# Loads at the start of a hybrid decoder block: x and the small columns go to ScalarE's queue, and weight grain 0 is loaded whole

## The chip, the cores and the metric

The kernel runs as one program on the 8 cores of one Trainium2 chip. Each core computes 64 of the 512 tokens, and no core sends anything to another. The metric is the device time of the slowest core in microseconds (us). Of three timed executions of the kernel before the median is 259.92 us (259.53 to 272.45).

## The reference

One layer over x (1 x 512 x 1024, float32), with D_FF = 2816:

```
for l in range(DEPTH):                                    # DEPTH = 1
    x = x + 0.5 * swiglu(rmsnorm(x, ffn1_norm[l]), ffn1_w_gate[l], ffn1_w_up[l], ffn1_w_down[l])
    p = rmsnorm(x, mix_norm[l]) @ w_in[l]
    y_a = gmlp_mixer(p[..., :512], p[..., 512:1024], ...)   # gelu, norm per head, causal 128x128 mix per head
    y_b = pool_mixer(p[..., 1024:], ...)                    # causal means over windows of 2, 4, 8, 16 tokens
    x = x + jnp.concatenate([y_a, y_b], axis=-1) @ w_out[l]
    x = x + 0.5 * swiglu(rmsnorm(x, ffn2_norm[l]), ffn2_w_gate[l], ffn2_w_up[l], ffn2_w_down[l])
return rmsnorm(x, final_norm)
# swiglu(h) = (silu(h @ w_gate) * (h @ w_up)) @ w_down
```

## The kernel before

Every core needs all the weights. The host packs them into `in_stream`, 76 grains of 1 MB (128 partitions x 2048 floats, so 8 KB a partition), in the order in which they are used: 22 grains of gate and up of the first FFN, 11 of its down projection, 6 of the mixer's input projection (v, z, u), 4 of the output projection, 22 of gate and up of the second FFN, 11 of its down projection. `w_raw` is a ring of 19 slots (`RING`) in SBUF, one grain to a slot.

All DMAs are issued by SyncE (SP), one after the other, in `load` and the lines around it (L217 to L250). From grain 19 on `load(n)` first waits until TensorE has used grain n-19 (`w_used`, counted up by the last matmul of each grain); then it issues one DMA of 1 MB (L223). A grain in `PIECED` (grain 0 and the last) is loaded as 4 DMAs of 256 KB (512 floats a partition, L226), each with a semaphore of its own, `piece_loaded[n, i]`. Grains 20 and up are issued behind the mixer's small tensors (L235 to L242).

The input of a core is `x_win`: 128 tokens, transposed, 8 blocks k of 128 channels by 128 tokens (512 KB). It comes in two halves (blocks 0 to 3, then 4 to 7; `x_loaded[0]`, `x_loaded[1]`). `cols` holds 32 columns of gains (128 partitions x 128 bytes). In SP's order they stand so: half 0 of x, `cols`, piece 0 of grain 0, half 1 of x, pieces 1 to 3 of grain 0, grain 1 and on.

At the start VectorE waits for `cols` and a half of x and makes `xm[k] = x_win[k] * gain[k]`, one instruction a block (L522, reached from the loop over KD). ScalarE warms up the table of Silu (`warm_up`, L459) and then squares each half of x (L463). TensorE's `gate_up(b)` (L289) uses one grain: 8 blocks for gate, 8 for up. For b = 0 each matmul of gate waits for its `xm[k]`, and every fourth block for its piece of grain 0 (in `arrived`). Behind `gate_up(0)` come the 8 sums of squares (L267). Each float32 matmul shows twice in the trace, so `gate_up` has 32 rows a grain.

Nothing else is reordered by a scheduler: each engine runs the order that is written. At the end, `down_own` (L345) uses the last 11 grains; then come x3, its norm, and two stores of the output (L248).

Of the kernel before, what the change touches and what calls it, by code (L numbers as in the profile page):

```python
# [30 lines left out]
PIECES = 4  # L31
# [3 lines left out]
MIXER_LOADS = 20  # L35
# [24 lines left out]
N_GRAINS = len(STREAM)  # L60
LAST = N_GRAINS - 1
AT = {what: n for n, what in enumerate(STREAM)}
PIECED = {0, LAST}


def build_block(nc: bass.Bass, x_t, stream, columns, pool_count, pool_w, spatial_w, spatial_bias, final_gain, out):
    with ExitStack() as ctx:  # L67
        def sb(name, shape, dt=F32):
            return ctx.enter_context(nc.sbuf_tensor(name, shape, dt))

        def sem(name):
            return ctx.enter_context(nc.semaphore(name))
# [4 lines left out]
        x_win = sb("x_win", [P, KD, P])  # L77
# [16 lines left out]
        cols = sb("cols", [P, N_COLS])  # L94
# [41 lines left out]
        x_loaded = [sem(f"x_loaded{h}") for h in range(2)]  # L136
        cols_loaded = sem("cols_loaded")
# [5 lines left out]
        w_loaded = [sem(f"w_loaded{s}") for s in range(RING)]  # L143
        piece_loaded = {(n, i): sem(f"piece_loaded{n}_{i}") for n in PIECED for i in range(PIECES)}
        half_set = sem("half_set")
# [48 lines left out]
        def used(*what):  # L194
            return w_used, AT[what] + 1
# [5 lines left out]
        def wide_used(c):  # L201

            return used("gate_up", 1, min(4 * c + 3, FB - 1))
# [7 lines left out]
        def piece(i):  # L211
            return slice(i * BANK, (i + 1) * BANK)

        half = KD // 2
        block = ctx.enter_context(nc.Block())

        @block.sync  # L217
        def _(sp):
            def load(n, pieces=range(PIECES)):
                if n >= RING:  # L220
                    sp.wait_ge(w_used, n - RING + 1)
                if n not in PIECED:
                    sp.dma_start(w_raw[:, n % RING, :], stream[n]).then_inc(w_loaded[n % RING], 16)  # L223
                    return
                for i in pieces:
                    sp.dma_start(w_raw[:, n % RING, piece(i)], stream[n, :, piece(i)]).then_inc(piece_loaded[n, i], 16)  # L226

            sp.dma_start(x_win[:, 0:half, :], x_t[:, 0:half, :]).then_inc(x_loaded[0], 16)
            sp.dma_start(cols[:, :], columns).then_inc(cols_loaded, 16)
            load(0, range(1))  # L230
            sp.dma_start(x_win[:, half:, :], x_t[:, half:, :]).then_inc(x_loaded[1], 16)
            load(0, range(1, PIECES))
            for n in range(1, MIXER_LOADS):
                load(n)
            sp.dma_start(counts[:, :, :], pool_count).then_inc(counts_loaded, 16)  # L235
            sp.dma_start(w_pool[:, :], pool_w).then_inc(pool_loaded, 16)
            sp.dma_start(w_spatial[:, :], spatial_w).then_inc(spatial_loaded, 16)
            for e in range(2):
                sp.dma_start(bias_bc[e * HEAD_DIM:(e + 1) * HEAD_DIM, :, :],
                             spatial_bias[e:e + 1, :, :].to_broadcast([HEAD_DIM, PAIRS, OWN])).then_inc(  # L240
                    bias_loaded[e], 16)
            sp.dma_start(gain_row[:, :], final_gain).then_inc(gain_loaded, 16)  # L242
            for n in range(MIXER_LOADS, N_GRAINS):
                load(n)
            for h in range(2):
                sp.wait_ge(out_ready[h], 1)
                cut = slice(h * 2 * P, (h + 1) * 2 * P)
                sp.dma_start(out[:, cut], x_gained[:, cut]).then_inc(out_stored[h], 16)  # L248
            for h in range(2):
                sp.wait_ge(out_stored[h], 16)  # L250

        @block.tensor
        def _(pe):
            HALVES = (slice(0, OWN), slice(OWN, P))

            def arrived(n, i):

                if n in PIECED:
                    if i % 4 == 0:
                        pe.wait_ge(piece_loaded[n, i // 4], 16)  # L260
                elif i == 0:
                    pe.wait_ge(w_loaded[n % RING],
                               16 * sum(m % RING == n % RING and m not in PIECED for m in range(n + 1)))

# [191 lines left out]
        @block.scalar  # L456
        def _(act):
            def warm_up(at, function):
                nc.scalar.activation(warm[:, at:at + 1], minus_half[:, 0:1], function)  # L459

            def squares(cut, n):

                nc.scalar.activation(square[:, cut, :], x_win[:, cut, :], ACT.Square).then_inc(squared, n)  # L463

            def square_own(at):
                nc.scalar.activation(square[:, 0:half, :].rearrange("p k t -> p (k t)"), x_own[:, :], ACT.Square,
                                     accum_out=sums[:, at:at + 1]).then_inc(squared, 1)

            act.wait_ge(half_set, 1)
            warm_up(0, ACT.Silu)  # L470
            for h in range(2):
                act.wait_ge(x_loaded[h], 16)
                squares(slice(h * half, (h + 1) * half), half)
            for g in range(CHUNKS):
                act.wait_ge(gate_ready, g + 1)
                if g >= 2:
                    act.wait_ge(hidden_ready, g - 1)
                nc.scalar.activation(silu[:, g % 2, :], gate[:, g % 2, :], ACT.Silu).then_inc(silu_ready, 1)  # L478
            for j in range(KD):
                act.wait_ge(xnew_ready, j + 1)  # L480
                squares(slice(j, j + 1), 1)
            warm_up(1, ACT.Gelu_apprx_tanh)
            act.wait_ge(*used("v", 1))
            act.wait_ge(r_ready, 2)
            nc.scalar.activation(v_gelu, ps[:, V_BANK, :], ACT.Gelu_apprx_tanh,
                                 scale=r[:, 1:2]).then_inc(vgelu_ready, 1)
            act.wait_ge(vgelu_ready, 1)
            nc.scalar.activation(v_square, v_gelu, ACT.Square).then_inc(vsquare_ready, 1)
            act.wait_ge(*used("u", 1))
            act.wait_ge(rdup_ready, 1)  # L490
            nc.scalar.activation(u_gelu, ps[:, U_BANK, 0:2 * P], ACT.Gelu_apprx_tanh,
                                 scale=r_dup[:, 0:1]).then_inc(ugelu_ready, 1)
            warm_up(2, ACT.Silu)
            act.wait_ge(x2_ready, 1)
            square_own(0)
            act.wait_ge(r_ready, 3)
            for c, (_, width) in enumerate(WIDE):
                act.wait_ge(*wide_used(c))
                if c >= 2:
                    act.wait_ge(hown_ready, c - 1)  # L500
                nc.scalar.activation(gated[OWN:, c % 2, 0:width], ps[0:OWN, GU_BANK[c % 2], 0:width], ACT.Silu,  # L501
                                     scale=r[0:OWN, 2:3]).then_inc(silu_ready, 1)
            act.wait_ge(x3_ready, 1)
            square_own(1)
            act.wait_ge(gained_ready, 1)
            act.wait_ge(r_ready, 4)
            nc.scalar.activation(x_gained[:, 2 * P:], gated[:, 0, 2 * P:], ACT.Copy,
                                 scale=r[:, 3:4]).then_inc(out_ready[1], 1)
# [280 lines left out]
```

## Time and profile before

| | |
|---|---|
| median of 3 timed executions | 259.92 us |
| profiled execution, its own time | 259.85 us |
| its span (first to last instruction of the slowest core, core 0) | 258.1 us |
| spans of cores 0 to 7 | 258.1, 257.7, 256.9, 255.6, 255.5, 254.2, 254.1, 258.1 us |
| granted clock of TensorE, cores 0 to 7 | 0.934, 0.931, 0.988, 0.998, 0.995, 0.994, 0.986, 0.998 |
| TensorE (PE) busy on core 0 | 230.8 us, 89% |
| DMA packets and bytes of core 0 | 13139 packets, 81.51 MB, mean 316 GB/s |
| DVE, ACT, POOL busy | 36.1, 20.4, 5.8 us |

The page divides the span into 40 slices of 6.45 us. A digit is a busy share in tenths; the DMA row is the share of the core's 16 DMA engines that were busy, and GB/s is what they moved. "SPq" is SyncE's queue of DMA issues: its rows give the time that SyncE spent on issuing, not the transfer. "To landing" is the time from the issue of a DMA until its last byte has arrived. GB/s times us is KB (150 GB/s over 10 us is 1.50 MB).

### The profile page before, as it was taken

Reading aid. Unit: us, or ns where it says so; the run is one execution under the profiler, and the core shown is the slowest. Engines: PE = TensorE matmul, PEld = TensorE weight load, DVE = VectorE, ACT = ScalarE, POOL = GpSimd, SP = SyncE. Lnnn points to the kernel's source line nnn. Section 1 sums busy time; section 2 is a strip of 40 time slices with the busy share of each in tenths; the row PEclk is TensorE's granted clock in tenths of the full one; section 3 lists DMA queues with packets and bytes.
Section 4 is the critical chain, followed back from the end, with each engine's and each line's share of the span. In section 5 each row is a group of like instructions: output and inputs, shape, how many; then the busy total and the mean of one; then the engine's idle time right before and its main releaser. Section 6 shows DMA issues by size and latency. Waiting matters only on the chain.

```text
span 258.1 us, 3543 instructions; the slowest of 8 cores (254.1 to 258.1 us)
## 1 busy us (share of the span) xinstructions
PE 230.8 (89%) x1592; PEld 167.9 (65%) x1592; DVE 36.1 (14%) x97; ACT 20.4 (8%) x41; POOL 5.8 (2%) x15
## 2 busy tenths in 40 slices
PE   0699999999999999999999999799999777777891
PEld 0699999999999998999984975233332224211220
DVE  1101111110011112211120251201110101100002
ACT  3000000000000000000012120101110100000001
POOL 1010000000010000000000200000000000000000
PEclk9999999999999999999999999988888888888887
DMA  4999999999999999999999999999999999999921
GB/s 82 347 319 314 343 345 343 336 334 333 329 313 345 325 343 345 349 336 325 319 334 342 345 343 347 349 345 333 340 358 338 344 317 321 343 340 340 295 92 41
DMA packets 13139, 81.51 MB, mean 316 GB/s; under 512 B 1602, under 2 KB 2114, under 8 KB 3652
## 3 DMA queue, kind: packets, MB, share of 16 engines
q1 hardware_dynamic: 13124, 81.29, 93.7%
q8 instruction: 12, 0.20, 0.4%
q14 instruction: 3, 0.02, 0.1%
HBM read 81.02 MB, written 0.26 MB: 315 GB/s over the span
## 4 chain that ended last, share of the span: by engine, by line
PE 63%; issue 31%; DMA 3%; DVE 1%; SPq 0%; POOLq 0%; POOL 0%; ACT 0%; ACTq 0%
PE ps L289 32%; PE ps L302 16%; PE ps L312 7%; PE ps L388 3%; DMA w_raw<-in_stream 3%; PE ps L371 3%; PE ps L267 1%; PE ps L432 0%; PE ps L362 0%; PE ps L401 0%; DVE x_own L656 0%; DVE xm L513 0%; PE ps L436 0%; PE ps L409 0%; POOLq L67 0%
## 5 line engine op out<-in xcount | busy, mean ns | idle before, releaser
L289 PE MATMUL ps<-xm,w_raw 128*128 128x128 f32 x704 | 81.8, 280 | 8.9 <-DMA w_raw<-in_stream 8.9
L289 PEld LDWEIGHTS ps<-xm,w_raw 128*128 128x128 f32 x704 | 81.4, 197 | 8.9 <-issue 8.9
L312 PE MATMUL ps<-w_raw,xm 128*64 128x512 f32 (+1 forms) x224 | 51.1, 610 | 5.3 <-DMA w_raw<-in_stream 4.5
L302 PE MATMUL ps<-hidden,w_raw 128*128 128x128 f32 x352 | 41.1, 277 | 0.0
L302 PEld LDWEIGHTS ps<-hidden,w_raw 128*128 128x128 f32 x352 | 39.9, 192 | 0.8 <-issue 0.8
L312 PEld LDWEIGHTS ps<-w_raw,xm 128*64 128x64 f32 x224 | 16.9, 150 | 34.0 <-issue 22.2
L345 PE MATMUL ps<-w_raw,hidden 128*64 128x512 f32 x88 | 25.4, 707 | 6.5 <-DMA w_raw<-in_stream 6.1
L345 PEld LDWEIGHTS ps<-w_raw,hidden 128*64 128x64 f32 x88 | 7.0, 153 | 23.0 <-issue 22.4
L513 DVE TENSOR_TENSOR gated<-ps,r_wide 128x256 f32<-128x256 f32 x11 | 4.7, 425 | 57.8 <-PE ps L289 57.7
L478 ACT ACTIVATE gated<-gated 128x256 f32<-128x256 f32 x11 | 4.6, 417 | 78.4 <-DVE gated L513 78.4
L513 DVE TENSOR_TENSOR h_own<-ps,gated 64x512 f32<-64x512 f32 (+1 forms) x6 | 3.9, 648 | 40.1 <-ACT gated L501 40.1
L501 ACT ACTIVATE gated<-ps,r 64x512 f32<-64x512 f32 (+1 forms) x6 | 3.9, 646 | 51.1 <-PE ps L312 41.6
L312 PE MATMUL ps<-w_raw,y_t 128*64 128x512 f32 x32 | 7.7, 597 | 0.0
L463 ACT ACTIVATE square<-x_win 128x128 f32<-128x128 f32 (+1 forms) x10 | 3.7, 374 | 46.2 <-DVE x_win L516 39.5
L388 PE MATMUL ps<-xm,w_raw 128*128 128x80 f32 x64 | 7.4, 276 | 0.0
L371 PE MATMUL ps<-w_raw,xm 128*128 128x512 f32 x16 | 7.3, 602 | 0.0
L388 PEld LDWEIGHTS ps<-xm,w_raw 128*128 128x128 f32 x64 | 7.2, 192 | 0.0
L564 DVE SCALAR_TENSOR_TENSOR scratch<-ps,r_wide 128x128 f32<-128x128 f32 x8 | 2.3, 292 | 33.2 <-PE ps L302 33.2
L687 POOL TENSOR_TENSOR r<-means,minus_half 128x1 f32<-128x1 f32 x4 | 2.2, 552 | 187.2 <-DVE means L534 187.2
L582 DVE COPY hidden<-ps 128x256 f32<-128x256 f32 (+1 forms) x6 | 2.4, 403 | 23.8 <-PE ps L334 23.7
L334 PEld LDWEIGHTS ps<-ident,h_own 64*128 64x128 f32 x22 | 1.9, 147 | 5.4 <-issue 5.4
L513 DVE TENSOR_TENSOR hidden<-ps,gated 128x256 f32<-128x256 f32 x11 | 4.7, 425 | 5.3 <-ACT gated L478 5.3
(67 smaller groups left out, 60.4 us busy)
## 6 DMA issues: line engine op xcount, KB each, us to landing
w_raw<-in_stream SPq DMA_DIRECT2D x74, 1024.0 KB, 33.5
w_raw<-in_stream SPq DMA_DIRECT2D x8, 256.0 KB, 16.9
x_win<-in_x SPq DMA_DIRECT2D x2, 256.0 KB, 5.3
w_pool<-in_pool SPq DMA_DIRECT2D x1, 256.0 KB, 28.7
w_spatial<-in_spatial SPq DMA_DIRECT2D x1, 256.0 KB, 26.6
out_own<-x_gained SPq DMA_DIRECT2D x2, 128.0 KB, 1.9
counts<-in_count SPq DMA_DIRECT2D x1, 128.0 KB, 30.1
bias_bc<-in_bias SPq DMA_DIRECT2D x2, 64.0 KB, 24.2
```

Source lines behind the costliest of these rows:

```text
L267: last = nc.tensor.matmul(ps[:, SUM_BANK, 0:1], square[:, k, :], ones[:, 0:1], start=k == 0, stop=k == KD - 1)
L289: last = nc.tensor.matmul(ps[:, GU_BANK[g % 2], cut], block_of(n, KD * side + k), xm[:, k, :], start=k == 0, stop=k == KD - 1)
L302: last = nc.tensor.matmul(ps[:, DOWN_BANK[j % 2], 0:P], block_of(n, i % BLOCKS), hidden[:, b, :], start=b == 0, stop=b == FB - 1)
L312: made = nc.tensor.matmul(ps[rows, bank, 0:width], stat, span(n, lo + e * apart, width), start=first, stop=last)
L345: last = nc.tensor.matmul(ps[rows, OUT_BANK, :], hidden[:, b, 0:OWN], span(n, i * BANK, BANK), start=b == 0, stop=b == FB - 1)
L371: last = nc.tensor.matmul(ps[:, V_BANK, :], xm[:, k, :], span(n, i * BANK, BANK), start=k == 0, stop=k == KD - 1)
L388: last = nc.tensor.matmul(ps[:, Z_BANK, c * ZT:(c + 1) * ZT], block_of(n, i % BLOCKS), xm[:, k, P - ZT:], start=k == 0, stop=k == KD - 1)
L463: nc.scalar.activation(square[:, cut, :], x_win[:, cut, :], ACT.Square).then_inc(squared, n)
L478: nc.scalar.activation(silu[:, g % 2, :], gate[:, g % 2, :], ACT.Silu).then_inc(silu_ready, 1)
L501: nc.scalar.activation(gated[OWN:, c % 2, 0:width], ps[0:OWN, GU_BANK[c % 2], 0:width], ACT.Silu, scale=r[0:OWN, 2:3]).then_inc(silu_ready, 1)
L513: return nc.vector.tensor_tensor(dst, a, b, ALU.mult)
L582: nc.vector.tensor_copy(hidden[:, 4 * c:4 * c + n, 0:OWN], ps[:, TURN_BANK[c % 2], 0:n * OWN].rearrange("p (j t) -> p j t", t=OWN)).then_i ...
```

## The change

The DMAs of x and of `cols` leave SyncE and are issued by ScalarE, ahead of everything else that ScalarE does, in the order half 0 of x, `cols`, half 1 of x. SyncE begins with the weights at once. Grain 0 is no longer in pieces: it is one DMA of 1 MB on `w_loaded[0]`, and TensorE waits for the whole of it ahead of its first matmul. Buffers, bytes, the rest of the stream, the last grain in its 4 pieces and all arithmetic are as before.

```
-PIECED = {0, LAST}
+PIECED = {LAST}
...
-            sp.dma_start(x_win[:, 0:half, :], x_t[:, 0:half, :]).then_inc(x_loaded[0], 16)
-            sp.dma_start(cols[:, :], columns).then_inc(cols_loaded, 16)
-            load(0, range(1))
-            sp.dma_start(x_win[:, half:, :], x_t[:, half:, :]).then_inc(x_loaded[1], 16)
-            load(0, range(1, PIECES))
-            for n in range(1, MIXER_LOADS):
+            for n in range(MIXER_LOADS):
                 load(n)
...
+            for h in range(2):
+                act.dma_start(x_win[:, h * half:(h + 1) * half, :], x_t[:, h * half:(h + 1) * half, :]).then_inc(
+                    x_loaded[h], 16)
+                if h == 0:
+                    act.dma_start(cols[:, :], columns).then_inc(cols_loaded, 16)
             act.wait_ge(half_set, 1)
             warm_up(0, ACT.Silu)
```

SyncE's queue at the start of the program, before:

```order
L228 DMA x_win<-in_x 128x512
L229 DMA cols<-in_columns 128x32
L226 DMA w_raw<-in_stream 128x512
L231 DMA x_win<-in_x 128x512
L226 DMA w_raw<-in_stream 128x512 x3
L223 DMA w_raw<-in_stream 128x2048 x18
L223 DMA w_raw<-in_stream 128x2048 [waits w_used]
```

The same place after the change:

```order
L223 DMA w_raw<-in_stream 128x2048 x19
L223 DMA w_raw<-in_stream 128x2048 [waits w_used]
L230 DMA counts<-in_count 128x256
L231 DMA w_pool<-in_pool 128x512
L232 DMA w_spatial<-in_spatial 128x512
```

Seven DMAs ahead of grain 1 have become one.

ScalarE at the start of the program, the difference (- before, + after; the line numbers move by 5):

```order
-L456 UNCONDITIONAL_BRANCH [waits barrier_Pool_Activation_PE_DVE_SP_release]
-L459 ACT_TABLE_LOAD
-L459 ACTIVATE warm<-minus_half 128x1 [waits half_set]
-L463 ACTIVATE square<-x_win 128x512 [waits x_loaded0]
-L463 ACTIVATE square<-x_win 128x512 [waits x_loaded1]
+L451 UNCONDITIONAL_BRANCH [waits barrier_Pool_Activation_PE_DVE_SP_release]
+L465 DMA x_win<-in_x 128x512
+L468 DMA cols<-in_columns 128x32
+L465 DMA x_win<-in_x 128x512
+L454 ACT_TABLE_LOAD
+L454 ACTIVATE warm<-minus_half 128x1 [waits half_set]
+L458 ACTIVATE square<-x_win 128x512 [waits x_loaded0]
```

Three DMA issues now stand ahead of the table load.

TensorE at the start of the program, before, up to the second grain:

```order
L289 MATMUL ps<-xm,w_raw 128x128 [waits xm_ready,piece_loaded0_0,ones_set]
L289 MATMUL ps<-xm,w_raw 128x128 [waits xm_ready] x3
L289 MATMUL ps<-xm,w_raw 128x128 [waits xm_ready,piece_loaded0_1]
L289 MATMUL ps<-xm,w_raw 128x128 [waits xm_ready] x3
L289 MATMUL ps<-xm,w_raw 128x128 [waits piece_loaded0_2]
L289 MATMUL ps<-xm,w_raw 128x128 x3
L289 MATMUL ps<-xm,w_raw 128x128 [waits piece_loaded0_3]
```

And after the change:

```order
L284 MATMUL ps<-xm,w_raw 128x128 [waits xm_ready,w_loaded0,ones_set]
L284 MATMUL ps<-xm,w_raw 128x128 [waits xm_ready] x7
L284 MATMUL ps<-xm,w_raw 128x128 x8
L262 MATMUL ps<-ones,square 128x1 [waits squared] x8
L284 MATMUL ps<-xm,w_raw 128x128 [waits w_loaded1]
```

The four waits for a piece have become one wait for the grain; the waits for `xm` stay.

## Rows read from the trace of the kernel before

**Rows 1.** The page, busy tenths and GB/s in 40 slices.

```profile
PE   0699999999999999999999999799999777777891
PEclk9999999999999999999999999988888888888887
DMA  4999999999999999999999999999999999999921
GB/s 82 347 319 314 343 345 343 336 334 333 329 313 345 325 343 345 349 336 325 319 334 342 345 343 347 349 345 333 340 358 338 344 317 321 343 340 340 295 92 41
```

**Rows 2.** TensorE's waits on core 0, 165 us on: total, times, longest.

```profile
PE ps L345 <- DMA w_raw<-in_stream: 6.1, 8, 1.0
PE ps L312 <- DMA w_raw<-in_stream: 4.5, 5, 1.2
```

**Rows 3.** Stretches of core 0 (PE, PEld, DVE, ACT, POOL busy, clock, DMA, GB/s).

```profile
10.00:20.00 10.00, 10.00 (x73) 10.00 (x73) 0.86 (x5) 0.22 (x1) 1.13 (x3) 1.00 1.01 353
20.00:165.00 145.00, 144.00 (x1212) 132.51 (x1210) 24.95 (x69) 12.55 (x28) 2.87 (x3) 1.00 1.00 336
200.00:240.00 40.00, 30.38 (x132) 10.12 (x132) 3.09 (x6) 1.83 (x3) 0.00 (x0) 0.81 1.00 335
```

**Rows 4.** SyncE's grains issued from 56 us to 215 us.

```profile
L223 SPq DMA_DIRECT2D w_raw<-in_stream x55: 356/2753/6951, 56.8 to 214.1; - x55
...
DMA to landing us min/median/max: 21.8/33.5/37.4
```

**Rows 5.** The first 10 us of cores 0, 6 and 7, in that order.

```profile
0.00:10.00 10.00, 1.10 (x5) 1.13 (x6) 1.34 (x7) 2.52 (x4) 0.73 (x7) 1.00 0.63 150
...
0.00:10.00 10.00, 1.62 (x7) 1.65 (x8) 1.75 (x8) 2.74 (x4) 0.73 (x7) 1.00 0.74 212
...
0.00:10.00 10.00, 0.02 (x1) 0.05 (x1) 0.88 (x4) 2.12 (x3) 0.72 (x7) 1.00 0.58 92
```

**Rows 6.** Timeline of SyncE's queue, core 0, start and duration.

```profile
0.79 0.39 SPq L228 DMA_DIRECT2D x_win<-in_x  x1
1.23 0.42 SPq L229 DMA_DIRECT2D cols<-in_columns  x1
1.70 0.42 SPq L226 DMA_DIRECT2D w_raw<-in_stream  x1
2.17 0.43 SPq L231 DMA_DIRECT2D x_win<-in_x  x1
5.57 36.74 SPq L223 DMA_DIRECT2D w_raw<-in_stream  x19
```

**Rows 7.** The DMA engines of core 0 from 2 to 4, 4 to 6, 6 to 8, 8 to 10 us.

```profile
2.00:4.00 2.00, 0.00 (x0) 0.00 (x0) 0.00 (x0) 0.27 (x2) 0.00 (x0) 1.00 0.51 135
4.00:6.00 2.00, 0.00 (x0) 0.00 (x0) 0.87 (x4) 0.63 (x1) 0.00 (x0) 1.00 0.75 84
6.00:8.00 2.00, 0.00 (x0) 0.00 (x0) 0.00 (x0) 0.00 (x0) 0.00 (x0) 1.00 0.81 181
8.00:10.00 2.00, 1.10 (x5) 1.13 (x6) 0.47 (x3) 0.41 (x1) 0.00 (x0) 1.00 1.01 339
```

**Rows 8.** Timeline of ScalarE, VectorE and TensorE, core 0, start and duration.

```profile
0.78 1.28 ACT L459 ACT_TABLE_LOAD   x1 [0.78 <-PEq L782]
2.08 0.20 ACT L459 ACTIVATE warm<-minus_half 128x1 f32<-128x1 f32 x1
...
4.20 0.63 ACT L463 ACTIVATE square<-x_win 128x512 f32<-128x512 f32 x1 [1.92 <-DMA x_win<-in_x]
4.96 0.87 DVE L522 TENSOR_SCALAR xm<-x_win,cols 128x128 f32<-128x128 f32 x4 [4.96 <-DMA cols<-in_columns]
...
8.90 6.35 PE L289 MATMUL ps<-xm,w_raw 128*128 128x128 f32 x32 [8.90 <-DMA w_raw<-in_stream]
9.54 0.88 DVE L522 TENSOR_SCALAR xm<-x_win,cols 128x128 f32<-128x128 f32 x4 [3.71 <-DMA x_win<-in_x]
```

## The prediction

> **What bounds the kernel now.** First I read the page's slices [rows 1]. The DMA row stands at 9 from the second slice to the 38th, and GB/s at some 340: the 16 DMA engines stream weights without a break. TensorE reads 9 as well, until its digits fall to 7 behind two thirds of the span. So both look like the bound, and only the waits tell them apart. In TensorE's waits from 165 us on [rows 2] the two largest are for `w_raw` from `in_stream`: 6.1 us in 8 waits at L345 and 4.5 us in 5 at L312, 10.6 us together. Up to 165 us TensorE is busy practically all the time (10.00 of 10, then 144.00 of 145 us [rows 3]), and it is behind the stream, not ahead of it: a grain issued from 56 us on lands 21.8 to 37.4 us after its issue, the median 33.5 [rows 4]. At 337 GB/s a grain of 1.05 MB takes 3.1 us, so some 11 grains are always queued at the DMA engines. In the last 80 us TensorE catches up and waits grain by grain. What ends last is therefore the stream of weights, with a short tail behind its last byte. The end can move if the stream starts sooner, runs at another rate or is held up for want of free slots; TensorE has 10.6 us in hand on core 0, and that is with a clock of only 0.81 in the stretch of 200 to 240 us [rows 3], so that the cores with a clock near 1 (table of the profile before) have more.
>
> The start of the stream shows in the end. In the first 10 us core 0 moved 150 GB/s (1.50 MB), core 6 212 (2.12 MB) and core 7 92 (0.92 MB) [rows 5]. Their spans are 258.1, 254.1 and 258.1 us. From core 7 to core 6 that is 1.20 MB, which at 0.337 MB/us is 3.6 us, against 4.0 us between the spans. Core 0 doesn't fit as well (0.62 MB less than core 6 would be 1.8 us, and the spans differ by 4.0), so early bytes are one part of a core's span and not all.
>
> **The change part by part.**
>
> The bytes. None is added or removed, and the last grain keeps its pieces. The steady part of the stream stays: 0 us.
>
> SyncE's issues. Before, the issues of half 0 of x, `cols` and half 1 of x take 0.39, 0.42 and 0.43 us [rows 6], and grain 1 is issued at 5.57 us behind seven DMAs. Afterwards SyncE issues a whole grain first. Behind that, issuing is not what limits: 19 grains take 36.74 us to issue [rows 6], 1.9 us each, because the queue is full and SyncE is held back; time saved ahead of a held-back issuer is worth nothing by itself. It can count only in the first 8 us, where the queues are not yet full.
>
> The first bytes. From 2 to 4, 4 to 6 and 6 to 8 us core 0 moves 135, 84 and 181 GB/s at busy shares of 0.51, 0.75 and 0.81; from 8 us on it is 339 at 1.01 [rows 7]. That is 0.80 MB in 6 us, where the full rate would give 2.02. Between 2 and 4 us the engines stand half idle: a handful of small DMAs is issued one by one. Between 4 and 8 us they are busy and move little: single packets stick. The change puts 1 MB at the head of one queue and x on another, so the idle part should go, and a stuck packet of weights now carries 8 KB in place of 2 KB. I cannot see from this trace whether packets would stick just as long. The bounds: at the least nothing is gained, 0 us. At the most the full rate holds from 2 us on: 8 us x 0.337 = 2.70 MB, less the 1.50 MB of now, is 1.20 MB or 3.6 us. Core 6 shows what the same DMAs reach with a good start, 0.62 MB over core 0 or 1.8 us. From 8 to 10 us the weights still come in 2 KB rows, and yet at 339 GB/s; so size is not the whole cause, and part of the slow start will stay. I take two thirds of core 6's lead, 0.4 MB, which is 1.2 us.
>
> x behind the weights. The two halves and `cols` now share the DMA engines with whole grains. At the best they land as early as they do now or earlier. At the worst each of their rows lets a row of weights of 8 KB past. They have 3 x 128 rows, 24 for each of the 16 engines, and 24 rows of weights for each engine are 3 grains, 9.3 us. With 2 us until the first byte, 3.6 us lost to the slow start as now (0.80 in place of 2.02 MB) and 1.6 us for x's own 0.54 MB, half 1 lands at 16.5 us. Now `xm` 4 to 7 start at 9.54 us [rows 8], so TensorE is at most 7.0 us late. I expect it 1 to 4 us late: its first matmul also waits for the whole of grain 0 and not for a quarter, but at 8.90 us [rows 8] it starts late already. The price in the end is 0 us, because 7.0 is less than 10.6 us in hand; the cover is TensorE's waits for weights behind 165 us, and without it the cost would be the 1 to 7 us in full. What is late next is `w_used` and with it SyncE's issue of grain 19 and on. There the cover is the queue: a grain is issued 21.8 us at the least ahead of its landing [rows 4], and 21.8 - 7.0 leaves 14.8 us, so the DMA engines don't run dry.
>
> A rule speaks here. The Trainium skill (DMA: Bandwidth & Descriptors, Queues, rings and completion order) has each DMA engine go round its queues, draining a packet of several descriptors from one before it turns to the next. By that rule half 0 would pass in one turn and half 1 behind two grains, at some 13 us, and the sum would be the same as by my row-by-row bound. No row of this trace shows two queues sharing.
>
> ScalarE. Three issues stand ahead of the table load, 3 x some 0.42 us with gaps, 1.4 us. The table load of 1.28 us now starts at 0.78 us and the warm-up ends at 2.28 [rows 8]; then it would end at 3.7 us. The first squares start at 4.20 us, held by x. So this costs 0 us, and at most 1.4 us if x came at once; behind it wait only the sums of squares, and they stand behind all 32 rows of grain 0 on TensorE.
>
> The sum: the span of the profiled execution 258.1 - 1.2 = 256.9 us; around it lie 259.85 - 258.1 = 1.75 us, which gives 258.65; the median of the runs is 0.07 us over the profiled execution's time: **258.7 us**.
>
> **The rivals.**
>
> Nothing changes. The slow stretch may belong to the start itself (all cores fetch at once) and not to these DMAs. For it: the engines are busy at 0.75 to 0.81 and yet slow [rows 7], and no idle issuer explains that. Against it: cores differ by 1.20 MB with the same DMAs [rows 5], so the start is not fixed. Time: 259.9 us. The Trainium skill (DMA: Bandwidth & Descriptors, Issuing engines are not separate DMA queues) says that all queues run on the same DMA engines and that a second issuer saves issue time alone; by that rule too the time would be 259.9 us.
>
> The start runs at full rate. For it: 339 GB/s as soon as the queues are full [rows 7]. Time: 259.9 - 3.6 = 256.3 us, less than 2% faster, so that even this case doesn't reach a clear gain.
>
> The start gets worse. Whole grains from the first issue on all 8 cores may jam the reads more than small pieces do; nothing in the rows shows this but the spread of the cores. Core 7's start on core 0 would cost 1.50 - 0.92 = 0.58 MB or 1.7 us: 261.6 us.
>
> Slower for want of x. Place: TensorE's first matmuls, waiting for `xm`. SyncE's queue holds many grains, and if the DMA engines served it ahead of ScalarE's queue, half 1 of x would come behind some 8 grains: 2 + 3.6 + 8 x 3.1 = 30.4 us, TensorE 20.9 us late. It decides from 10.6 us of lateness on, that is when half 1 lands behind 20.1 us; from there each microsecond costs one. Time: 259.9 + 20.9 - 10.6 = 270.2 us. For it: the landing times of 33.5 us show how deep a queue gets [rows 4]. Against it: it needs the second queue to be starved, and not shared with. By the rule on turns named above its chance would be near nothing.
>
> **How the numbers follow.** A measurement of this kernel can tell about 2%, 5.2 us, from no change. Gain of 0.4 to 2.4 us (forecast, 258.7): 0.60. Nothing changes (259.5 to 260.3): 0.24. Full rate (down to 256.3): 0.06. Worse start (to some 262): 0.07. Starved x (270): 0.03. The forecast and no change hold 0.84 and reach from 257.5 to 260.3; the bound of the first bytes takes the low end to 256.3 and half of the worse start the high end to 261.2. Faster by over 2% would need 254.7 us, below the bound: 0.02 for what I have not seen. Slower: 0.03 for the starved x and 0.01 for a bad start. Same: 0.94.
>
> **What would show each step.** Right: more than 150 GB/s in the first 10 us of core 0, at some 190; the DMA row at 9 up to the same slice; waits of TensorE for `w_raw` behind 165 us smaller than 10.6 us by its lateness; landing times of 20 us and more from 56 us on. Half 1 of x should land between 9 and 16.5 us. Wrong: a TensorE without waits for weights at the end, a landing of x behind 20 us, a DMA digit under 9 in the middle, or a rate other than some 337 GB/s there. The last is the largest risk to the number, since 1% of the rate is 2.4 us, twice the gain that I forecast.

## The result, and the profile after

| | before | after |
|---|---|---|
| median of 8 timed executions each, taken in turn | 259.48 us | 258.04 us |
| lowest to highest | 258.52 to 272.45 | 257.06 to 284.51 |
| ratio to before, 95% interval | | 0.9934, [0.9909, 0.9959] |
| profiled execution, its time | 259.85 us | 258.13 us |
| its span; slowest core | 258.1 us; cores 0 and 7 | 256.4 us; core 2 |
| mean span of the 8 cores | 256.3 us | 255.0 us |

The change gains 0.66%, 1.7 us, with an interval of 1.1 to 2.4 us: real, and far below 2%. The ratio leaves out one execution before (272.45 us) and three after (278.86 to 284.51 us, in which two or four cores were granted a clock of 0.82 to 0.84).

The page of the changed kernel, slices of 6.41 us, which answer to [rows 1]:

```profile
PE   0059999999999999999999999979999999987791
PEclk9999999999999999999999999999888888888886
DMA  6999999999999999999999999999999999999921
GB/s 139 276 368 340 320 354 339 343 351 343 298 332 335 330 334 344 343 340 345 345 335 348 345 341 355 325 313 335 340 349 337 360 330 349 344 341 349 284 79 41
```

The DMA row still reads 9 to the same slice and the rate in the middle is the same. Only the ends differ: 139 in place of 82 GB/s in the first slice, and TensorE starts a slice later.

The stretches of core 2 (columns as in [rows 3]); they answer to [rows 5], [rows 7] and [rows 3]:

```profile
0.00:10.00 10.00, 0.00 (x0) 0.00 (x0) 0.00 (x0) 1.70 (x3) 0.73 (x7) 1.00 0.74 179
...
2.00:4.00 2.00, 0.00 (x0) 0.00 (x0) 0.00 (x0) 1.49 (x2) 0.00 (x0) 1.00 0.70 182
4.00:6.00 2.00, 0.00 (x0) 0.00 (x0) 0.00 (x0) 0.00 (x0) 0.00 (x0) 1.00 1.15 245
6.00:8.00 2.00, 0.00 (x0) 0.00 (x0) 0.00 (x0) 0.00 (x0) 0.00 (x0) 1.00 0.85 163
8.00:10.00 2.00, 0.00 (x0) 0.00 (x0) 0.00 (x0) 0.21 (x1) 0.00 (x0) 1.00 1.02 306
...
20.00:165.00 145.00, 145.00 (x1233) 136.23 (x1232) 24.52 (x69) 11.83 (x26) 3.99 (x6) 1.00 0.99 339
...
200.00:240.00 40.00, 37.10 (x162) 12.60 (x160) 3.09 (x6) 1.83 (x3) 0.00 (x0) 0.81 0.99 344
```

From 4 to 6 us the rate is 245 GB/s in place of 84 on core 0 before; on the mean of the eight cores it is 258 in place of 62. In the first 10 us the eight cores move 176, 209, 179, 216, 185, 222, 182 and 216 GB/s, where they moved 150, 128, 150, 125, 128, 158, 212 and 92: the mean is 198 in place of 143. From 10 to 20 us the mean is 342 in place of 357, so that by 20 us a core has moved 5.40 MB in place of 5.00. At 0.337 MB/us those 0.40 MB are 1.2 us, and the mean span is 1.3 us shorter. The busy share of the DMA engines from 2 to 4 us is hardly higher, 0.73 on the mean of the cores in place of 0.66.

The timeline of the same core at the start (start and duration), which answers to [rows 6, 8]:

```profile
0.78 0.41 ACTq L465 DMA_DIRECT2D x_win<-in_x  x1
0.79 22.64 SPq L223 DMA_DIRECT2D w_raw<-in_stream  x15
1.22 0.46 ACTq L468 DMA_DIRECT2D cols<-in_columns  x1
1.71 0.45 ACTq L465 DMA_DIRECT2D x_win<-in_x  x1
2.19 1.28 ACT L454 ACT_TABLE_LOAD   x1 [2.19 <-issue]
...
9.79 0.63 ACT L458 ACTIVATE square<-x_win 128x512 f32<-128x512 f32 x1 [6.09 <-DMA x_win<-in_x]
13.47 0.87 DVE L522 TENSOR_SCALAR xm<-x_win,cols 128x128 f32<-128x128 f32 x4 [13.47 <-DMA cols<-in_columns]
13.90 2.04 PE L284 MATMUL ps<-xm,w_raw 128*128 128x128 f32 x8 [13.90 <-DVE xm L522]
17.20 0.88 DVE L522 TENSOR_SCALAR xm<-x_win,cols 128x128 f32<-128x128 f32 x4 [2.85 <-DMA x_win<-in_x]
17.54 2.71 PE L284 MATMUL ps<-xm,w_raw 128*128 128x128 f32 x11 [1.59 <-DVE xm L522]
```

TensorE now starts at 13.90 us (8.90 before) and stops once more for half 1 of x. The three DMAs of ScalarE land at 9.7, 13.4 and 17.2 us, 3.7 us apart, though the one in the middle has 16 KB and the others 256 KB. What they have in common is 8 rows for each DMA engine, and 3.7 us is a grain of weights (8 rows of 8 KB for each engine, 3.1 us) and a little more. The sums of squares behind grain 0 begin at 21.8 us in place of 15.1 on core 0 before: by these two cores TensorE is 6.7 us late. Each core against itself it is 5.1 to 8.5 us late, 6.9 on the mean (21.8 against 15.0).

TensorE's waits for weights on core 2 behind 165 us, and the landing of the grains issued from 55 us on ([rows 2, 4]):

```profile
PE ps L340 <- DMA w_raw<-in_stream: 4.0, 5, 1.1
```

```profile
L223 SPq DMA_DIRECT2D w_raw<-in_stream x55: 327/2596/5583, 55.0 to 210.5; - x55
...
DMA to landing us min/median/max: 22.4/33.2/35.2
```

Of the 10.6 us of waits 4.0 are left; 6.7 went into the lateness, on a core with the clock at 0.81, as core 0 had before. On the six cores with a clock near 1 these waits are 11.9 to 14.1 us; before they were 17.1 to 19.6. The queue at the DMA engines is as deep as it was.

### The profile page after: what moved, and what is told of

Read it like the earlier page. It is cut to its first block, busy times and chain, and to the rows that moved or that the text cites. A ratio compares the mean times of both kernels' runs of the same rounds, so it can differ in the third digit from the quotient of the medians.

```text
span 256.4 us, 3539 instructions; the slowest of 8 cores (253.9 to 256.4 us)
## 1 busy us (share of the span) xinstructions
PE 229.4 (89%) x1592; PEld 168.0 (66%) x1592; DVE 36.1 (14%) x97; ACT 20.4 (8%) x41; POOL 5.8 (2%) x15
## 4 chain that ended last, share of the span: by engine, by line
PE 63%; issue 28%; DMA 6%; DVE 1%; ACTq 0%; POOLq 0%; POOL 0%; ACT 0%
PE ps L284 31%; PE ps L297 16%; PE ps L307 7%; DMA x_win<-in_x 6%; PE ps L383 3%; PE ps L366 3%; PE ps L262 1%; PE ps L427 0%; PE ps L357 0%; PE ps L396 0%; DVE xm L513 0%; DVE x_own L656 0%; PE ps L431 0%; PE ps L404 0%; POOLq L67 0%
## 5 line engine op out<-in xcount | busy, mean ns | idle before, releaser
L307 PE MATMUL ps<-w_raw,xm 128*64 128x512 f32 (+1 forms) x224 | 50.4, 610 | 0.8 <-DVE xm L513 0.8
L340 PE MATMUL ps<-w_raw,hidden 128*64 128x512 f32 x88 | 24.7, 705 | 4.2 <-DMA w_raw<-in_stream 4.0
L522 DVE TENSOR_SCALAR xm<-x_win,cols 128x128 f32<-128x128 f32 x16 | 4.0, 284 | 16.6 <-DMA cols<-in_columns 13.5
## 6 DMA issues: line engine op xcount, KB each, us to landing
w_raw<-in_stream SPq DMA_DIRECT2D x4, 256.0 KB, 27.0
x_win<-in_x ACTq DMA_DIRECT2D x2, 256.0 KB, 12.2
w_pool<-in_pool SPq DMA_DIRECT2D x1, 256.0 KB, 28.6
w_spatial<-in_spatial SPq DMA_DIRECT2D x1, 256.0 KB, 26.1
```

The costliest lines, as they stand in the source:

```text
L307: made = nc.tensor.matmul(ps[rows, bank, 0:width], stat, span(n, lo + e * apart, width), start=first, stop=last)
L340: last = nc.tensor.matmul(ps[rows, OUT_BANK, :], hidden[:, b, 0:OWN], span(n, i * BANK, BANK), start=b == 0, stop=b == FB - 1)
L522: return nc.vector.tensor_scalar(dst, a, column, None, ALU.mult)
```

## The experiments

Each ratio is to the kernel before, on the same chip; medians differ from chip to chip (the kernel before: 260.99, 261.26 and 258.38 us in the three groups), so ratios are compared. The rate given is the mean of the eight cores over the first 10 us. The mean span is the mean over the eight cores, and where several executions are named also over those that the ratio uses. The theory of the first group: the gain lies in the first 8 us, where packets stick, and comes from what a stuck packet carries (A). Its rival: it comes from two queues at work (B).

### The changed kernel again

> The changed kernel once more, as the yardstick of its neighbours on the same chip. Both theories: ratio to before 0.991 to 0.996. By the theory of the early bytes its cores move on the mean some 0.4 MB more than before's by 20 us, and the last weights land 1.2 us sooner; half 1 of x lands at 15.5 to 18 us, and TensorE goes on at L284 behind it.

Measured: 259.28 us, ratio 0.9942 [0.9910, 0.9974], 199 GB/s. On a third chip, with the last group:

> The changed kernel as the yardstick of its neighbours on this chip: ratio to before 0.991 to 0.997; mean rate of the cores in the first 10 us some 198 GB/s.

Measured: 257.24 us, ratio 0.9960 [0.9937, 0.9984], 203 GB/s. The gain repeats on both chips, 0.6 and 0.4%. The mean span is 1.6 us shorter than before on the first (256.0 against 257.6 us) and 1.4 us on the second (254.3 against 255.6).

### Grain 0 whole, everything on one queue

```
-PIECED = {0, LAST}
+PIECED = {LAST}
...
-            load(0, range(1))
+            load(0)
             sp.dma_start(x_win[:, half:, :], x_t[:, half:, :]).then_inc(x_loaded[1], 16)
-            load(0, range(1, PIECES))
```

> Before's order on the one queue of SyncE, but grain 0 as one DMA of 1 MB (x half 0, cols, grain 0, x half 1, grain 1). Theory A, the gain comes from what a stuck packet carries (8 KB in place of 2 KB): nearly the whole gain, 1.0 to 1.7 us under before, rate of the first 10 us near the 198 GB/s (mean of cores) of the changed kernel. Theory B, it comes from having two queues at work, so that one fills the other's gaps: no gain, 0 +- 0.4 us, rate near before's 143 GB/s. Half 1 of x lands behind grain 0, at 10 to 12 us, and TensorE is late by 1 to 2 us, which is free.

Measured: 260.05 us, ratio 0.9972 [0.9947, 0.9998], 206 GB/s. TensorE starts at 9.69 us and its sums at 14.7, not late. Without the second queue the rate of the changed kernel is there in full, and of the gain about half (0.7 us, the interval reaching from 0.1 to 1.4, where A expected 1.0 to 1.7; it overlaps that of the changed kernel). In the mean spans it is 1.1 of the changed kernel's 1.6 us (256.5 us). In the rate A is borne out and B is not; in time the larger part of the gain is there, and a smaller part may be left to the other half of the change.

### Two queues, grain 0 in pieces

```
-PIECED = {LAST}
+PIECED = {0, LAST}
```

(against the changed kernel)

> The changed kernel, but grain 0 still in 4 pieces of 256 KB on SyncE's queue, x and cols on ScalarE's. Theory A (what a stuck packet carries): no gain, 0 +- 0.4 us, some 143 GB/s in the first 10 us. Theory B (two queues at work): the whole gain, 1.2 to 1.7 us, some 198 GB/s. By sharing row by row: the first rows of weights are 2 KB, so half 0 and part of cols land sooner than in the changed kernel: pieces 0 to 3 are 32 rows for each engine, more than the 24 of x and cols, so half 1 lands at some 8 to 11 us in place of 17, and TensorE starts as in before.

Measured: 261.42 us, ratio 1.0040 [1.0015, 1.0066]: slower than before, by 1.0 us. The second queue alone loses. The rate is 157 GB/s, near A's 143 and not B's 198, but it is split. Core 0 of this kernel in the first 10 us, from 4 to 6 and from 6 to 8 us, core 1 in the first 10 us, and the spans of all cores:

```profile
0.00:10.00 10.00, 0.00 (x0) 0.00 (x0) 0.00 (x0) 1.79 (x3) 0.72 (x7) 1.00 0.69 106
...
4.00:6.00 2.00, 0.00 (x0) 0.00 (x0) 0.00 (x0) 0.00 (x0) 0.00 (x0) 1.00 1.10 89
6.00:8.00 2.00, 0.00 (x0) 0.00 (x0) 0.00 (x0) 0.00 (x0) 0.00 (x0) 1.00 0.88 79
...
0.00:10.00 10.00, 0.52 (x2) 0.55 (x3) 0.87 (x4) 2.12 (x3) 0.72 (x7) 1.00 0.76 214
```

```profile
core 0: 258.3 us, clock 0.995
core 1: 256.3 us, clock 0.987
core 2: 255.0 us, clock 0.992
core 3: 259.7 us, clock 0.995
core 4: 258.4 us, clock 0.993
core 5: 254.7 us, clock 0.991
core 6: 258.5 us, clock 0.998
core 7: 256.2 us, clock 0.994
```

The rates are 106, 214, 204, 101, 101, 211, 102 and 220 GB/s. In each pair of neighbours (0 and 1, 2 and 3, 4 and 5, 6 and 7) one core gets half of what the other gets, and ends 2.0 to 4.7 us later. The metric is the slowest core, so what counts is the poorest start and not the mean: over all executions the mean span is 257.3 us, 0.3 under before, but the span of the slowest core is 259.6 us on the mean, 0.8 over before (258.8). Half 1 of x lands at 12.5 us on core 3 (1.7 + 10.8) and at 10.1 us on the quickest core, in part later than the 8 to 11 I had expected.

From 4 to 6 us the engines of core 0 are as busy here (1.10) as those of core 2 of the changed kernel (1.15), and move 89 GB/s in place of 245. So the pieces are not slow for want of issued DMAs.

### All on one queue, grain 0 in front

```
+            load(0)
+            for h in range(2):
+                sp.dma_start(x_win[:, h * half:(h + 1) * half, :], ...).then_inc(x_loaded[h], 16)
+                if h == 0:
+                    sp.dma_start(cols[:, :], columns).then_inc(cols_loaded, 16)
+            for n in range(1, MIXER_LOADS):
+                load(n)
```

> All on SyncE's queue: grain 0 whole, then x half 0, cols, x half 1, then grain 1. Theory A: gain of 1.0 to 1.7 us, as the changed kernel. Theory B: none. x half 1 lands some 1 to 2 us behind grain 0, at 9 to 11 us. If the head of the queue matters (a large DMA first, so that the idle stretch of 2 to 4 us is filled), this one is ahead of the one where x comes first; if not, the two agree within 0.4 us.

Measured: 260.66 us, ratio 0.9960 [0.9924, 0.9997], 222 GB/s. In time it agrees with both the changed kernel and the one with x in front; the intervals don't separate them. The head of the queue shows in the rate of the first 10 us (222 against 206), but not by 20 us, when a core has moved 5.36 MB here and 5.34 there, and not clearly in the time. TensorE's sums begin at 15.9 us, 0.8 us late.

### cols first, x as one DMA

```
+            act.dma_start(cols[:, :], columns).then_inc(cols_loaded, 16)
+            act.dma_start(x_win[:, :, :], x_t[:, :, :]).then_inc(x_loaded[0], 16)
```

(in place of the three DMAs; all who wait for x wait on `x_loaded[0]`)

> The changed kernel, but ScalarE issues cols first and then x as one DMA of 512 KB with rows of 4 KB: 16 rows for each DMA engine in place of 24. Theory of sharing row by row (each row of x lets one 8 KB row of weights past): x lands 8 rows sooner, some 3 us, at 13 to 14.5 us; cols at 8 to 10 us. Rival, each engine drains a packet of several rows from one queue at a turn: x lands behind one or two grains, no later than 11 us, and the changed kernel's 17 us had another cause. The time in both: as the changed kernel, within 0.5 us, since the lateness of TensorE is free either way and the bytes are the same.

The timeline of core 7:

```profile
0.79 0.40 ACTq L464 DMA_DIRECT2D cols<-in_columns  x1
...
1.22 0.46 ACTq L465 DMA_DIRECT2D x_win<-in_x  x1
...
13.86 1.66 DVE L519 TENSOR_SCALAR xm<-x_win,cols 128x128 f32<-128x128 f32 x8 [13.86 <-DMA x_win<-in_x]
14.29 5.28 PE L284 MATMUL ps<-xm,w_raw 128*128 128x128 f32 x32 [14.29 <-DVE xm L519]
```

Measured: ratio 0.9939 [0.9910, 0.9969]. `cols` lands at 8.4 us and x at 13.7, in 16 rows and not 24, 3.5 us sooner than half 1 of x in the changed kernel. That is the row-by-row sharing. The packet records say the same: while the 256 rows of ScalarE's queue pass, 292 rows of 8 KB do (core 7); in the changed kernel it is 423 beside 384 (core 2). The time is the changed kernel's; TensorE's lateness (19.4 - 15.1 = 4.3 us in place of 6.7) is free in both.

### Grains 0 to 3 in pieces

```
-PIECED = {LAST}
+PIECED = {0, 1, 2, 3, LAST}
```

(against the changed kernel)

> The changed kernel, but grains 0 to 3 in 4 pieces each, so that all weights of the first 12 us come in rows of 2 KB. Theory A (what a stuck packet carries): fewer bytes by 10 us than in the changed kernel, some 143 GB/s, and 0.8 to 1.7 us over it. Theory B (two queues): as the changed kernel. By sharing row by row x half 1 lands by 8 to 11 us.

Measured: 262.57 us, ratio 1.0077 [1.0051, 1.0103], 149 GB/s, four cores at 99 to 118. It is 3.6 us over the changed kernel (1.0077 - 0.9939, of 261 us, with the kernel of one DMA for x, which ran on the same chip, as the yardstick), more than A expected, and in A's direction. By 20 us a core has moved 4.69 MB on the mean and not 5.39; at 0.337 MB/us the 0.70 MB are 2.1 us, and the mean span is 2.2 us longer (258.5 against 256.3 in the profiled executions).

Counted in the trace's packet records, packets that start in the first 8 us and take over 500 ns are 40 a core before, 60 after, 41 with grain 0 whole on one queue, 47 with two queues and pieces, 46 here, on the mean 0.8 to 0.95 us each. They carry 2.2 KB before, 7.2 KB after, 8.1 KB on one queue, 2.1 and 2.0 KB in pieces. That alone is not the whole of it: of the 0.56 MB that a core with grain 0 whole on one queue moves more than before in those 8 us, such packets carry 0.25 MB. The rest lies in the average row. From 4 to 8 us a row of 2 KB takes 370 to 435 ns on the mean on the cores with a poor start (0, 3, 4 and 6 with two queues and pieces; 1, 3 and 4 before), and from 8 to 10 us 84 to 104 ns on the same cores. A row of 8 KB takes 438 to 512 ns from 4 to 8 us with grain 0 whole on one queue, and some 390 ns from 30 us on. So in the slow start a small row costs nearly as much as a large one. On the good cores (core 1 with two queues and pieces: 118 ns) it does not.

### x held back: after grain 1, after grain 3, after grain 7

```
+            act.wait_ge(w_loaded[3], 16)      # 1, 3 or 7
             for h in range(2):
                 act.dma_start(x_win[:, h * half:(h + 1) * half, :], ...
```

The theory here: the stream sets the end, TensorE has a stock of waits, and only behind that stock each microsecond costs one. The rival: TensorE's start sets the end.

> The changed kernel, but ScalarE waits until grain 1 has landed before it issues x and cols, so that TensorE starts far later. Grain 1 lands at some 8 to 9 us, x half 1 then some 12 us later, at 20 to 22 us, TensorE 11 to 12 us later than in before. Theory (the stream of weights sets the end and TensorE has 10.6 us in hand on a core with the clock at 0.81, 13 to 19 us on the others): 0 to 2 us over the changed kernel, TensorE's waits for weights behind 165 us near 0 on a core with the low clock. Rival (TensorE's start sets the end): 4 us over the changed kernel, as it is 4 us later than there.

> The same with the wait for grain 3: it lands at some 14 to 15 us, x half 1 at 26 to 28 us, TensorE 17 to 18 us later than in before. Theory: past what TensorE has in hand, so a core with the low clock ends 6 to 8 us over the changed kernel, a core at full clock 0 to 3 us; the slowest core decides, 3 to 8 us over. Rival (TensorE's start sets the end): 10 us over the changed kernel. Third possibility, that SyncE's wait for w_used starves the DMA engines: their digit falls under 9 in the middle.

> The changed kernel, with ScalarE waiting for grain 7 before it issues x and cols. Grain 7 lands at some 27 us, TensorE gets half 1 of x at some 43 us and is some 36 us later than in before, 12 us later than with the wait for grain 3, where TensorE still waited 2.0 us for weights at the end. Theory (TensorE has 17 to 20 us in hand at full clock, and past that each microsecond costs one): spans of the full-clock cores rise by 9 to 13 us over those with the wait for grain 3, to 267 to 271 us, and TensorE waits for no weights behind 165 us. Rival (the stream of weights alone sets the end): 258 us as there.

Measured, with the start of the sums of squares as the clock of lateness. Starts, waits and spans are means of the eight cores of the profiled execution (before: 15.0 us); all cores had a clock above 0.99, but for two at 0.94 in the second row:

| x held until | sums at | late by | waits for weights left | mean span | ratio to before |
|---|---|---|---|---|---|
| not (changed kernel, repeated) | 21.8 us | 6.8 us | 14.1 us | 256.0 us | 0.9942 [0.9910, 0.9974] |
| not (`cols` first, x as one DMA) | 19.7 | 4.8 | 13.7 | 256.3 | 0.9939 [0.9910, 0.9969] |
| grain 1 | 33.4 | 18.4 | 4.6 | 256.3 | 0.9966 [0.9925, 1.0006] |
| grain 3 | 40.1 | 25.1 | 0.2 | 257.5 | 0.9985 [0.9946, 1.0024] |
| grain 7 | 51.9 | 37.0 | 0 | 269.0 | 1.0524 [1.0476, 1.0571] |

The second, third and fourth row ran on one chip, the last on another. TensorE's waits with x held until grain 3, core 2 (total, times, longest); the other seven cores have no such wait left:

```profile
PE ps L340 <- DMA w_raw<-in_stream: 2.0, 3, 0.9
```

TensorE's waits and the busy tenths with x held until grain 7:

```profile
PE ps L284 <- DVE xm L523: 45.6, 2, 43.0
PE ps L448 <- ACT square L461: 1.7, 1, 1.7
```

```profile
PE   0000003999999999999999999999988999999991
DMA  6999999999999999999979879797999999999801
```

A start 18 us late costs nothing that can be measured at full clock: the ratio has only two executions behind it, its interval overlaps that of the row above, and the mean spans of the profiled executions are the same (over all executions that the ratios use they are 256.6 and 256.1 us). One 25 us late costs some 1.2 us. Behind that the price is one for one: with the wait for grain 7 TensorE is 11.9 us later than with the wait for grain 3, and the mean span is 11.5 us longer. The two ran on different chips, but both are bound by TensorE: from the sums to the end of the span there are 217.0 to 217.3 us on seven cores with the wait for grain 3 and 217.0 to 217.2 on all eight with the wait for grain 7. (By the ratios the step is 0.0539 or 14.0 us of 260, as the kernel before, which waits for its stream, is 2 us quicker on the second chip.) With the wait for grain 7 no wait for weights is left, and the DMA row falls to 7 and 8 in the middle, as SyncE's wait for `w_used` now holds the stream up; the least time from issue to landing has fallen to 5.7 us. Both rivals that I named are refuted: the one that TensorE's start always counts, and the one that it never does.

All this is for cores at full clock. In an execution with the wait for grain 1 two cores were granted 0.94 and 0.95 and took 262.8 and 263.1 us, beside 255.9 to 257.7 us on the other six; with the wait for grain 3 two cores at 0.94 and 0.95 took 269.1 and 269.4 us. In the second row of the table the two cores at 0.94 took 256.2 and 256.0 us. The ratios of the held-back kernels hold no execution with such cores. What a core in that state has in hand is the 10.6 us of [rows 2], of which the changed kernel leaves 4.0; a start 18 us late is more than that.

### One queue, grain 0 in front, x in one DMA

```
+            load(0)
+            sp.dma_start(cols[:, :], columns).then_inc(cols_loaded, 16)
+            sp.dma_start(x_win[:, :, :], x_t[:, :, :]).then_inc(x_loaded[0], 16)
+            for n in range(1, MIXER_LOADS):
+                load(n)
```

(in place of the seven DMAs ahead of grain 1; all who wait for x wait on `x_loaded[0]`)

> All on SyncE's queue: grain 0 whole, cols, then x as one DMA of 512 KB with rows of 4 KB, then grain 1. Theory A (large rows at the start, the second queue does nothing): rate of the first 10 us at 220 GB/s or more, no core under 200, and 0.5 to 2.0 us under before, level with the changed kernel or up to 0.7 us ahead of it, while TensorE starts at some 10 us and is practically not late. Theory B (the second queue gives the gain): level with before.

Measured: 257.05 us, ratio 0.9960 [0.9937, 0.9984], 225 GB/s, no core under 206; the changed kernel beside it had 257.24 us and 0.9960. TensorE's start and its waits for weights behind 165 us, core 7:

```profile
10.03 5.33 PE L287 MATMUL ps<-xm,w_raw 128*128 128x128 f32 x32 [10.03 <-DVE xm L520]
```

```profile
PE ps L343 <- DMA w_raw<-in_stream: 11.5, 10, 2.8
PE ps L310 <- DMA w_raw<-in_stream: 7.3, 7, 1.8
```

It has the changed kernel's gain with one queue (its mean span is 1.3 us under before, that of the changed kernel 1.4), and TensorE keeps 18.8 us of waits in hand.

With x in front of `cols` and grain 0 instead:

> All on SyncE's queue: x as one DMA with rows of 4 KB, cols, then grain 0 whole and the rest. Theory A: the first rows that stick carry 4 KB, so between before and the one with grain 0 in front: 0.3 to 1.5 us under before, 190 to 215 GB/s. If only the size of the weights' rows matters and not what stands first, it is level with the one with grain 0 in front within 0.5 us. TensorE starts at 8 to 10 us.

Measured: 257.64 us, ratio 0.9979 [0.9953, 1.0005], 217 GB/s, sums at 15.9 us. It is 0.6 us behind the one with grain 0 in front in the medians, within both intervals: what stands first matters little or not at all.

## Why the prediction was right, and where it was not

**The bound.** Right, and shown: at full clock a start of TensorE 18 us late left the time as it was, and the early bytes pass through to the end. 0.40 MB more by 20 us shortened the mean span by 1.3 us, and 0.70 MB less, with four grains in pieces, lengthened it by 2.2 us.

**The gain of the first bytes.** I put 0.4 MB and 1.2 us into the sum; measured are 0.40 MB on the mean of the cores, and 1.7 us (1.1 to 2.4) in the ratio of times. The number stood on a choice of two thirds of one core's lead, inside bounds of 0 and 3.6 us, so that 0.40 MB came out is partly luck. That whole grains move more at the start than pieces is shown from both sides: whole grain on one queue has the rate (206 GB/s), pieces on two queues don't (157). No run changed the length of the weights' rows without changing the number of DMAs, but the engines were as busy with pieces as with whole grains, and the packet records have the small rows nearly as long as the large ones. The reason that I gave, what a stuck packet carries, accounts for 0.25 of 0.56 MB there. The other part of the reason, that the idle stretch between 2 and 4 us would be filled by the second queue, found no support: the busy share there went from 0.66 to 0.73, and the queue alone made the kernel 0.4% slower. The slowest core gained more than the mean (1.7 against 1.3 us in the profiled spans): the lowest rate of a core rises from 92 to 176 GB/s.

**Nothing changes.** This rival, at 0.24, lies outside the interval. But its half of the Trainium skill (DMA: Bandwidth & Descriptors, Issuing engines are not separate DMA queues), that a second issuer saves issue time alone, agrees with the runs in the rate: with whole grains one queue reaches 206 to 225 GB/s, two reach 198 to 211. The gain came, for the most part at least, from the other part of the diff.

**x behind the weights.** This step missed. I expected TensorE 1 to 4 us late; it was 6.7 us by the profiled cores and 5.1 to 8.5 us core by core, so that four of the eight cores passed my bound of 7.0. Half 1 of x landed at 17.2 us on core 2, and from 15.7 to 17.8 over the cores, where I had given 9 to 16.5. What failed is the choice inside the bounds: I took the row-by-row case for the worst, and it is simply what happens; the bound itself was short, as 423 rows of weights passed beside 384 on core 2 and not 384. Each row of ScalarE's queue let about one row of weights past, as these counts, the spacing of 3.7 us and the run with 16 rows show. The rule of the Trainium skill that I weighed there (DMA: Bandwidth & Descriptors, Queues, rings and completion order), by which I had half 1 at some 13 us, is not what these rows show; the measurement decides. It cost the time nothing because the step behind it, 10.6 us in hand, held: 10.6 - 6.7 = 3.9, and 4.0 us are left on core 2, which now has the low clock that core 0 had before.

**w_used.** Right: the least time from issue to landing is 22.4 us, where I had allowed it to fall to 14.8.

**Slower for want of x.** The mechanism exists but not its cause: x was shared with, not starved. Where it decides is later than I worked out, at full clock: 25 us of lateness cost some 1.2 us, and 37.0 us cost 15.0 (mean span 269.0 us against 254.0 for the changed kernel on the same chip). The stock at full clock can be read off: before, the cores with a clock of 0.99 and more took 239.8 to 242.1 us from the sums to the end, and without any wait for weights it is 217.1 us. That leaves 22.7 to 25.0 us, of which 18.4 to 19.6 show as waits for weights; where the rest is made up stays open.

**ScalarE.** Right: the table load runs from 2.19 us, the warm-up ends at 3.7, and the squares wait for x until 9.79.

## What to carry to other kernels

Where one stream of loads runs from the first microsecond to the end, ask how many bytes the slowest core has moved by 10 or 20 us: they come off the end at the rate of the stream, and here it took whole grains with their large rows in the first microseconds to get them, not a second queue. A small transfer on a second queue was not quick beside a stream of large rows. Its landing time went by its number of rows, each of which let a large one past, so give it few rows or put it in the stream's own queue at the place where it is needed. And what a late start costs is read off the far end of the trace, from the waits that the late engine has in hand there on the core with the lowest clock.

## What had not been expected of the hardware

- In the first 8 us some 40 to 60 packets a core take over 500 ns, and these take 0.76 to 0.95 us on the mean in every variant, whether they carry 2 or 8 KB. From 8 us on rows of 2 KB ran at 339 GB/s [rows 7]. Why the start is like this stays open; only what it costs was tried.
- In this slow start two neighbouring cores seem to share something. With grain 0 in pieces on two queues they get 106 and 214, 204 and 101, 101 and 211, 102 and 220 GB/s, and yet the sums of the pairs are alike, 305 to 322. With grain 0 whole and in front on one queue and x in one DMA the pairs have 446 to 455, and no core less than 206. What the two share, no run here shows.
- A DMA of 16 KB took as long as one of 256 KB on the same queue (3.7 us each), beside a stream of 8 KB rows.
